# Input pieces, tile order, gates and bias rows of the mixer stage rearranged in a one-layer decoder kernel

### Which function is being tuned?

```python
proj = x @ w_in + b_in                       # 2048 -> 6 * 2048
xr, gr, ca, cg, g_rnn, g_conf = split(proj)
xr = causal_dwconv(xr, rnn_conv_w, rnn_conv_b)          # 4 taps
h = rg_lru(xr, w_a, b_a, w_x, b_x, lam)      # gates per block of 128, scan over all tokens
y_rnn = (h * gelu(gr)) @ w_rnn_out
c = causal_dwconv(ca * sigmoid(cg), conf_dw_w, conf_dw_b)   # 31 taps
c = silu(layer_norm(c, conf_ln_g, conf_ln_b))
y_conf = c @ w_conf_out + b_conf_out
merged = sigmoid(g_rnn) * y_rnn + sigmoid(g_conf) * y_conf
x = layer_norm(ALPHA * x + merged @ w_mix_out, ln1_g, ln1_b)
x = layer_norm(ALPHA * x + cross_attention(x, mem, w_q, w_k, w_v, w_o), ln2_g, ln2_b)
# PEER: each token takes 8 heads * 16 of 16384 experts, a row of peer_u and one of peer_v each
x = layer_norm(ALPHA * x + peer(x, w_q, sub_keys, peer_u, peer_v), ln3_g, ln3_b)
```

### What was edited?

- The four input tiles and the first `xr` tile are loaded and split in halves of 1024 columns (512 KB), with a semaphore for each half.
- The tiles have another order over the 16 steps: step 0 has two window tiles, `gr` and `grnn` tiles come earlier, steps 13 and 14 take cfo tiles 4 to 15, step 15 has one `rnn` tile.
- TensorE makes the gates before the last tile of a step, not in its middle.
- The bias rows of `grnn`, `gconf` and `out` are two rows of 4 KB in memory, added in PSUM by TensorE (`bias_row`), where they were broadcast to 128 partitions by DMA and added by VectorE. The four rows of the window tiles and the mask are stored repeated and read as plain blocks.
- The larger ring begins with the fifth `mix` tile, and `mem` and the norm rows are loaded ahead of that tile; `load_row` of `b_cg0` and `b_ca0` moves from step 0 to step 1, the softplus of `lam` from ahead of step 0 into it.
- The gathers and the norm rows are untouched.

```diff
--- before.py
+++ after.py
@@ -108,13 +108,12 @@
 
 def mixer_order():
 
-    names = ("cg0", "ca0"), ("cg1", "ca1"), ("gr", "grnn", "gconf", "rnn", "cfo")
-    window0, window1, squares = ([(n, k) for n in part for k in range(KC if part is names[2] else HK)] for part in names)
-    gr, grnn, gconf, rnn, cfo = (squares[i * KC:(i + 1) * KC] for i in range(5))
-    slots = [window0[:3], window0[3:10], window0[10:] + gr[:2], gr[2:5] + window1[:6], window1[6:12] + gr[5:7],
-             window1[12:] + gr[7:12], gr[12:] + grnn[:5], grnn[5:14], grnn[14:] + gconf[:7], gconf[7:],
-             rnn[:6], rnn[6:10], rnn[10:11] + cfo[:4], rnn[11:12] + cfo[4:8], rnn[12:13] + cfo[8:12], cfo[12:]]
-    return slots, rnn[13:]
+    window0, window1 = ([(n, k) for n in part for k in range(HK)] for part in (("cg0", "ca0"), ("cg1", "ca1")))
+    gr, grnn, gconf, rnn, cfo = ([(n, k) for k in range(KC)] for n in ("gr", "grnn", "gconf", "rnn", "cfo"))
+    slots = [window0[:2], window0[2:9], window0[9:], gr[:3] + window1[:6], window1[6:12] + gr[3:7],
+             window1[12:] + gr[7:14], gr[14:] + grnn[:6], grnn[6:14], grnn[14:] + gconf[:7], gconf[7:],
+             rnn[:5], rnn[5:9], rnn[9:11] + cfo[:4], rnn[11:12] + cfo[4:9], rnn[12:13] + cfo[9:], rnn[13:14]]
+    return slots, rnn[14:]
 
 
 SLOTS, REST = mixer_order()
@@ -125,7 +124,7 @@
 LATER += [(n, k) for n in ("v", "xo", "pq") for k in range(HK if n == "pq" else KC)]
 
 
-MORE_FROM = LATER[0]
+MORE_FROM = LATER[RING - 3]
 
 
 def load_order():
@@ -164,6 +163,7 @@
         square = [consts[:, k * P:(k + 1) * P] for k in range(5)]
         vec = sb("vec", [P, NCOLS])
         half_b = sb("half_b", [P, 2 * KC])
+        halves_of_p = sb("partition_halves", [2, P])
         decay = sb("decay", [P, 2 * KC])
         eps = sb("eps", [P, 1])
         stat = sb("stat", [P, 8])
@@ -229,6 +229,7 @@
 
         t1, t2, gfm = tm
         sp = [cst[:, k * KC:(k + 1) * KC] for k in range(8)]
+        twice = cst
         *cst_sum, conf_mean, conf_sd = (cstat[:, k * OWN:(k + 1) * OWN] for k in range(4))
 
         cwq, keys = cwin[:, 0:HALF], cwin[:, HALF:HALF + 2 * NK]
@@ -268,6 +269,9 @@
         gw_in = sem("gates_in")
         x96_made = sem("x_window_made")
         xr_half = sem("lru_input_half")
+        halves_in = sem("partition_halves_in")
+        w_piece = [sem(f"w_piece{s}") for s in range(2)]
+        x_piece = [sem(f"x_piece{i}") for i in range(8)]
         x_hi_made, x_lo_made = sem("x_hi_made"), sem("x_lo_made")
         w_hi_made, w_lo_made = sem("w_hi_made"), sem("w_lo_made")
         row_in = {n: sem(f"in_{n}") for n in ("b_cg0", "b_cg1", "b_ca0", "b_ca1") + ROWS[2:]}
@@ -285,7 +289,7 @@
             i = turn.pop(0)
             turn.append(i)
             place[t], before[t] = i, last.get(i)
-            nth[t] = nth[last[i]] + 1 if i in last else 1
+            nth[t] = (nth[last[i]] if i in last else 0) + (t[0] != "xw" and t != ("xr", 0))
             last[i] = t
 
         def tile(t):
@@ -304,19 +308,11 @@
         def load_row(eng, name, dst):
 
             if name[:-1] in row_names:
-                src = dram["rows"][ROWS.index(name[:-1])]
                 k = int(name[-1])
-                for n, start, w in ((OWN, 0, BANK), (HALO, BANK, M)):
-                    for b in range(P // n):
-                        part = src[k * HALF + b * w:k * HALF + (b + 1) * w]
-                        eng.dma_start(dst[b * n:(b + 1) * n, start:start + w], part.unsqueeze(0).to_broadcast([n, w]))\
-                           .then_inc(row_in[name], 16)
+                eng.dma_start(dst[:, 0:BANK + M], dram["window_rows"][2 * row_names.index(name[:-1]) + k])\
+                   .then_inc(row_in[name], 16)
                 return
-            src = dram["rows"][ROWS.index(name)]
-            for k in range(2):
-                eng.dma_start(dst[k * OWN:(k + 1) * OWN, :],
-                              src[k * HALF:(k + 1) * HALF].unsqueeze(0).to_broadcast([OWN, HALF]))\
-                   .then_inc(row_in[name], 16)
+            eng.dma_start(dst[0:2, :], dram["rows"][ROWS.index(name) - 2]).then_inc(row_in[name], 16)
 
         with nc.Block() as block:
             @block.sync
@@ -328,7 +324,7 @@
                         if place[t] >= RING:
                             sp.wait_ge(xr_half, 2 * KC)
                     elif old[0] == "xw":
-                        sp.wait_ge(x_lo_made, old[1] + 1)
+                        sp.wait_ge(x_lo_made, 2 * old[1] + 2)
                         sp.wait_ge(x96_made, old[1] + 1)
                     elif old[0] == "xr":
                         sp.wait_ge(w_lo_made, 2 * old[1] + 2)
@@ -337,22 +333,33 @@
                     n = dram[t[0]].shape[-1]
                     sp.dma_start(tile(t)[:, 0:n], dram[t[0]][t[1]]).then_inc(loaded[place[t]], 16)
 
+                def load_half(t, h, done):
+                    sp.dma_start(tile(t)[:, h * HALF:(h + 1) * HALF], dram[t[0]][t[1]][:, h * HALF:(h + 1) * HALF])\
+                      .then_inc(done, 16)
+
+                for h in range(2):
+                    load_half(("xw", 0), h, x_piece[h])
+                    load_half(("xr", 0), h, w_piece[h])
+                for q in range(1, 4):
+                    for h in range(2):
+                        load_half(("xw", q), h, x_piece[2 * q + h])
                 for t in order_a:
-                    load(t)
+                    if t[0] != "xw" and t != ("xr", 0):
+                        load(t)
                     if t == ("xw", 3):
                         sp.dma_start(vec[:, :], dram["vecs"]).then_inc(vec_in, 16)
-                        sp.dma_start(mask[:, :], dram["mask"].to_broadcast([P, SEQ])).then_inc(mask_in, 16)
+                        sp.dma_start(mask[:, :], dram["mask"]).then_inc(mask_in, 16)
                         sp.dma_start(gw[:, :], dram["gates_w"][0]).then_inc(gw_in, 16)
                     if t == ("xr", 1):
                         sp.dma_start(consts[:, :], dram["consts"]).then_inc(const_in, 16)
-                    if t == ("rnn", KC - 1):
-
+                        sp.dma_start(halves_of_p[:, :], dram["partition_halves"]).then_inc(halves_in, 16)
+                for t in order_b:
+                    if t == MORE_FROM:
                         sp.wait_ge(xr_half, 2 * KC)
                         sp.dma_start(mem[:, :].rearrange("p (m n) -> p m n", m=2),
                                      dram["mem"].rearrange("(m p) n -> p m n", p=P)).then_inc(mem_in, 16)
                         sp.dma_start(ln_rows[:, :], dram["ln_rows"]).then_inc(ln_in, 16)
                         sp.dma_start(row_pick[:, :], dram["ln_row_pick"]).then_inc(ln_in, 16)
-                for t in order_b:
                     load(t)
                     if t == ("pq", 0):
                         sp.dma_start(keys, dram["keys"]).then_inc(keys_in, 16)
@@ -376,7 +383,8 @@
                 pool.memset(xp[:, 0:RNN_K - 1], 0.0).then_inc(G.sem, G.mark("pad"))
 
                 for q in range(4):
-                    in_ring(pool, ("xw", q))
+                    for h in range(2):
+                        pool.wait_ge(x_piece[2 * q + h], 16)
                     pool.tensor_copy(x96[:, q * 4 * WIN:(q + 1) * 4 * WIN].rearrange("p (k t) -> p k t", t=WIN),
                                      tile(("xw", q))[:, :].rearrange("p (k t) -> p k t", t=SEQ)[:, :, SEQ - WIN:])\
                         .then_inc(x96_made, 1)
@@ -417,6 +425,14 @@
                             ins = pe.matmul(psum[k * OWN:(k + 1) * OWN, 2 * p + b, :], lhs_k,
                                             tile(t)[:, k * w + b * BANK:k * w + (b + 1) * BANK], start=first, stop=last)
                     ins.then_inc(tile_used.sem, tile_used.mark(t))
+
+                def bias_row(name, row, pick, p):
+
+                    pe.wait_ge(row_in[name], 16)
+                    for b in range(2):
+                        ins = pe.matmul(psum[:, 2 * p + b, :], pick, row[0:2, b * BANK:(b + 1) * BANK],
+                                        start=False, stop=True)
+                    ins.then_inc(E.sem, E.mark(f"biased_{name}"))
 
                 def window_tile(t):
 
@@ -453,8 +469,8 @@
                     pe.wait_ge(w_lo_made, 2 * c + s + 1)
                     for k in range(HK):
                         kk = s * HK + k
-                        if c == 0 and k % 4 == 0:
-                            pe.wait_ge(x_lo_made, kk // 4 + 1)
+                        if c == 0 and k % 2 == 0:
+                            pe.wait_ge(x_lo_made, kk // 2 + 1)
                         wh, wl = w_hi[s][:, k * P:(k + 1) * P], w_lo[s][:, k * P:(k + 1) * P]
                         xh, xl = x_hi[:, kk * SEQ:(kk + 1) * SEQ], x_lo[:, kk * SEQ:(kk + 1) * SEQ]
                         pe.matmul(xr_bank, wh, xh, start=kk == 0, stop=False)
@@ -491,7 +507,7 @@
 
                 def lru_out(k):
 
-                    pe.wait_ge(V.sem, V.at("grnn"))
+                    pe.wait_ge(A.sem, A.at("th_rnn"))
```

(146 more changed lines are left out.)

### What does the profiler show before the change?

One profiled execution on the slowest core, in us unless ns is written; L12 is line 12 of the kernel. 1 busy time (PEld: TensorE's weight loads), 2 busy tenths in 40 slices (PEclk: granted clock), 3 DMA queues, 4 the chain that ended last, 5 costly groups with the idle time before them and its releaser, 6 DMA issues.

```text
span 1163.6 us, 11506 instructions; the slowest of 8 cores (1156.1 to 1163.6 us)
## 1 busy us (share of the span) xinstructions
PE 946.5 (81%) x4712; PEld 448.6 (39%) x4712; DVE 518.0 (45%) x899; ACT 212.4 (18%) x285; POOL 129.3 (11%) x148
## 2 busy tenths in 40 slices
PE   4799999999889999898679996825999768666665
PEld 3455455555445556333126531712434322111111
DVE  4334478778774743401001000489999870000001
ACT  4334133433234553300001100110000000000000
POOL 1000000000000000000000010042334322322310
PEclk9999999999999999898999999766555658999999
DMA  9998799999999989999999999899999999999996
GB/s 261 314 320 276 240 327 330 335 331 333 339 323 348 311 291 311 321 349 345 335 347 340 335 342 339 271 324 345 344 320 347 344 326 343 345 331 340 346 327 239
DMA packets 54852, 376.26 MB, mean 323 GB/s; under 512 B 6392, under 2 KB 7032, under 8 KB 10000
## 3 DMA queue, kind: packets, MB, share of 16 engines
q1 hardware_dynamic: 33328, 235.80, 60.4%
q0 software_dynamic: 18432, 134.23, 33.9%
q10 hardware_dynamic: 3040, 5.51, 1.8%
HBM read 373.94 MB, written 0.52 MB: 322 GB/s over the span
## 4 chain that ended last, share of the span: by engine, by line
DMA 40%; PE 37%; DVE 12%; issue 7%; ACT 3%; ACTq 1%; SPq 0%; POOL 0%; DVEq 0%; POOLq 0%
DMA ring<-d_peer_v,expert_rows 16%; PE psum L417 8%; DMA ring<-d_peer_u,expert_rows 6%; PE psum L460 4%; PE psum L461 4%; PE psum L462 4%; PE psum L430 4%; DMA ring<-d_cg 3%; DMA ring<-d_k 3%; DMA ring<-d_xo 3%; DMA ring<-d_q 3%; DMA ring<-d_mix 2%; PE psum L646 2%; DVE work L1407 2%; DMA ring<-d_rnn 2%
## 5 line engine op out<-in xcount | busy, mean ns | idle before, releaser
L767 PE MATMUL psum<-ring,act_spread 128*64 128x512 f32 x512 | 124.7, 612 | 64.5 <-DMA ring<-d_peer_v,expert_rows 64.5
L750 PE MATMUL psum<-x_rows,pick_row 128*128 128x512 f32 x256 | 140.9, 681 | 22.6 <-DVE work L1407 22.2
L1407 DVE SCALAR_TENSOR_TENSOR work<-ring,psum 128x1024 f32<-128x1024 f32 x128 | 148.0, 1218 | 13.1 <-DMA ring<-d_peer_u,expert_rows 11.5
L460 PE MATMUL psum<-x_hi,w_hi 128*128 128x512 f32 x256 | 103.1, 403 | 16.0 <-DVE w_lo L1008 14.1
L417 PE MATMUL psum<-ring,work 128*64 128x512 f32 x384 | 92.8, 622 | 25.4 <-DMA ring<-d_xo 10.7
L1246 DVE SCALAR_TENSOR_TENSOR residual<-residual,psum 128x1024 f32<-128x1024 f32 x3 | 3.7, 1221 | 244.8 <-PE psum L767 194.3
L461 PE MATMUL psum<-x_lo,w_hi 128*128 128x512 f32 x256 | 101.1, 395 | 0.0
L462 PE MATMUL psum<-x_hi,w_lo 128*128 128x512 f32 x256 | 101.0, 395 | 0.0
L750 PEld LDWEIGHTS psum<-x_rows,pick_row 128*128 128x128 f32 x256 | 62.4, 301 | 100.0 <-DVE work L1407 98.4
L417 PE MATMUL psum<-ring,x_window 128*64 128x512 f32 x384 | 87.5, 598 | 10.1 <-DMA ring<-d_gconf 6.3
L767 PEld LDWEIGHTS psum<-ring,act_spread 128*64 128x64 f32 x512 | 32.2, 138 | 157.5 <-DMA ring<-d_peer_v,expert_rows 109.0
(11 more groups left out here) (226 smaller groups left out, 1047.3 us busy)
## 6 DMA issues: line engine op xcount, KB each, us to landing
ring<-d_xr SPq DMA_DIRECT2D x16, 1024.0 KB, 14.6
ring<-d_cg SPq DMA_DIRECT2D x16, 1024.0 KB, 17.9
ring<-d_ca SPq DMA_DIRECT2D x16, 1024.0 KB, 13.9
ring<-d_gr SPq DMA_DIRECT2D x16, 1024.0 KB, 10.8
ring<-d_grnn SPq DMA_DIRECT2D x16, 1024.0 KB, 12.0
ring<-d_gconf SPq DMA_DIRECT2D x16, 1024.0 KB, 17.4
ring<-d_rnn SPq DMA_DIRECT2D x16, 1024.0 KB, 16.1
ring<-d_cfo SPq DMA_DIRECT2D x16, 1024.0 KB, 10.3
```

What stands on the lines that cost most here:

```text
L460: pe.matmul(xr_bank, wh, xh, start=kk == 0, stop=False)
L750: ins = pe.matmul(psum[:, 2 + 2 * (i % 3) + b, :], pick[:, t * QUAD:(t + PARTS) * QUAD], x_rows[:, k * HALF + b * BANK:k * HALF + (b + 1) ...
L767: ins = pe.matmul(psum[k * OWN:(k + 1) * OWN, b, :], spread[:, n * OWN:(n + 1) * OWN], ring[g % SLOTS_ALL][:, k * HALF + b * BANK:k * HALF ...
L1407: dve.scalar_tensor_tensor(junk[k][:, :], ring[t % SLOTS_ALL][:, k * HALF:(k + 1) * HALF], 1.0, pair(1 + i % 3), ALU.mult, ALU.mult, accum ...
```

### How long did it take before?

| what | before |
|---|---|
| time, median of 3 (lowest to highest) | 1193.67 us (1192.04 to 1198.3) |
| span of the profiled execution, slowest core | 1163.6 us (cores 1156.1 to 1163.6) |
| TensorE matmul busy | 946.5 us, 81% |
| VectorE / ScalarE / GpSimd busy | 518.0 / 212.4 / 129.3 us |
| moved by DMA | 376.26 MB, mean 323 GB/s |
| chain that ended last | DMA 40%, PE 37%, DVE 12%, issue 7% |

### Did it help?

Slower: a run takes 1.4% more time than it did.

| | before | after |
|---|---|---|
| time, median (lowest to highest) | 1192.86 us (1189.07 to 1198.3) | 1211.89 us (1210.63 to 1213.58) |
| ratio, 95% interval | | 1.0143 (1.0111 to 1.0175) |
| span of the profiled execution, slowest core | 1163.6 us | 1209.0 us |
| moved by DMA | 376.26 MB, 323 GB/s | 374.72 MB, 310 GB/s |
| TensorE matmul busy, slowest core | 946.5 us | 1004.7 us |

What follows compares the result with a forecast made beforehand. Transfers were taken to set the kernel, with TensorE having to start earlier or the ring to hold more before 480 us. Gains of 6 + 3 + 5 + 2 less 4 made 12 us: 1182 us, range 1170 to 1195.

Steps and rivals of the forecast that it cites:

- The sum: Whole kernel: 6 us start, 3 bytes, 5 late steps, 2 tile order, less 4 lost, making 12 us gained.
- rival of the slow side: Gates last and four later cfo tiles eat the 12 us and 6 more, 1200 us; chance of slower 0.10.
- gates last holding up the recurrence: In each of 16 steps, the recurrence's second half moves into the next chunk's evacuation, 1 us lost per step.
- the later cfo tiles holding back the larger ring: Late in the mixer, four later cfo tiles (7.8 us) delay the release of the larger ring.
- The start: Step 0: second input chunk starts near 40 instead of 48.65 us, with one tile less behind it; 6 us gained.
- The bytes: Bias rows: three broadcasts of 512 KB become 8 KB each; 1.5 MB is 4.5 us, of which 3 are counted.
- The gaps in the transfers: Mixer: of 7.5 us empty after 390 us some 5 go; tile order fills perhaps 2 at 120 to 150 us.
- The late mix tiles' wait: Late steps: four mix tiles may load before the 10.8 us wait for the last input chunk, within the 5 us gain.
- A bias product: TensorE: three bias products at 1.91 us each, as a norm row, two in steps that wait for transfers anyway.
- The bare gates wait of step 15: Steps 0 and 15: the wait for the gates is left uncovered, counted with the bias products as 4 us lost.
- 4 us of losses: TensorE: three bias products plus a bare gates wait in steps 0 and 15, 4 us lost together.

Runs made afterwards that it cites:

- the first four experiments: Kernel after with low parts zero, gates in the middle, old tile order, or start of before: 1177.86, 1177.04, 1202.0 and 1224.19 us.

### Why was the prediction wrong?

**Main cause.** The change was forecast to take 12 us away, to 1182 us, and took 1211.9 us where the kernel before took 1192.9 us. TensorE's granted clock fell to 0.81 in stretches of some 160 us in the mixer, the first 490 us, where TensorE sets the pace. On the slowest core of after it was at 0.81 from 59 to 219 and from 321 to 482 us. 160 us at 0.81 hold some 130 us of full-clock work, so by this estimate a stretch can cost up to 30 us. In the trace `mix`, the first matrix behind the mixer, ended 18 to 28 us later than on the same core before with one such stretch (543 to 551 us) and 45 to 60 us later with two (569 to 579 us); before, it ended at 518 to 527 us. The kernel before had no such stretch in its profiled execution, and its four executions took 1189 to 1198 us. That a fall of the clock has this effect was shown inside one execution of one kernel (after, with the input and the first weight tile loaded whole and a third window tile in the first step): four cores with a stretch at 0.81 from about 42 to 202 us ended `mix` at 545 to 548 us and the program at 1179 to 1197 us, two undisturbed cores at 521 and 525 and at 1161 and 1171 us.

The Trainium skill, TensorE: Matmul & The Clock Gate, Part 1, describes a peak-current limiter that takes a die to 13/16 of the clock and holds it while the load lasts. 13/16 is 0.8125 and agrees with the 0.81 of the stretches; the die doesn't, since here pairs of cores fell, 6 and 7 without 4 and 5 of the same die. Nor does the hold: the first stretch of core 2 ended at 219 us, with TensorE busy without a gap from 60 to 240 us.

**The step that failed.** The sum took TensorE's work at the durations of the trace before, where the clock was 1.00 in the mixer but for the moment after a pause. The prediction named no rival in which the clock changes; the runs showed 0.81 in its place, for 155 to 321 of the first 490 us on each core of after. Its rival of the slow side was another, gates last holding up the recurrence and the later cfo tiles holding back the larger ring, at 1200 us. The runs speak against the first: with the gates in the middle the kernel took 1196.8 us, beside 1191.7 us of the kernel after on the same chip, and gates last alone in the kernel before took 1195.1 us where before took 1197.4. The second doesn't show: with the low parts zero and the clock whole in the mixer, the order of after ended `mix` at 519 to 523 us.

**What held and what did not, term by term.**

- The start was to gain 6 us. The second input chunk began at 46.5 us before and at 39.3 us after, the mean of eight cores each, 7.2 us gained.
- The bytes were to fall by 1.5 MB. The ScalarE queue moved 5.51 MB before and 3.96 MB after.
- The gaps in the transfers were to be filled by some 7 us. With the low parts zero and the clock whole, the DMA share of one core was 0.96 and 0.98 in 60 to 240 and 240 to 480 us, against 0.93 and 0.96 before, which is 0.03 x 180 + 0.02 x 240 = 10 us. By bytes it is less: in 480 us the eight cores moved 152.9 MB on average, 151.5 before, and 1.4 MB more are 4 us at 340 GB/s, with the earlier start in them. The late mix tiles' wait of 30.64 us at the end of `mix` is gone from the chain.
- A bias product was put at 1.91 us and took 1.91 us at the full clock. The bare gates wait of step 15, which the prediction had in its 4 us of losses, was 5.6 us. Not foreseen: TensorE also waited 0.6 to 2.7 us for the row of b_grnn to land, once.
- The sum of 12 us as a whole is not borne out. Where the clock was whole in the profile, with the low parts zero, the executions gained 0.46%, some 5 us, beside the kernel before on the same chip, and their shortest was 8.0 us below the shortest of before (1170.3 and 1178.3 us). The fewer bytes and the 1.4 MB together are a lead of 9 us at 480 us, an estimate at 340 GB/s. In one execution of after, cores 6 and 7 (mean clock 0.896 and 0.892) ended at 1143.5 and 1151.4 us, 12.8 and 12.2 us ahead of the same cores of before; but in another, cores 0 and 1 at clocks of 0.885 and 0.902 ended 8.9 us behind and 4.7 us ahead of theirs, and other pairs were slow in both. Which term was too large isn't shown.
- On a chip where the kernel after has short stretches at 0.81, mostly 9 to 27 us in each step on one core, the change gained some 4 us in each of two comparisons (ratios 0.9966 and 0.9965, 0.9936 to 0.9996 and 0.994 to 0.9991).

**What stays open.** Why the kernel after has the long stretches in its profile on the first chip and the kernel before does not. The kernel before is not free of disturbance everywhere: on the chip of the first four experiments, where a stretch lasts 160 us too, 6 of its 19 executions took 1208 to 1243 us, with mean clocks down to 0.79 on single pairs of cores; none of them was profiled. Neither the input loaded whole nor the old tile order alone keeps the stretches away (both had cores at 0.81 from 36 to 43 us on, on that chip).

The times there do point at gates last. Counting executions above 1186 us, there were 10 of 11 in the two kernels with gates last and full operands (the input loaded whole, the old tile order), against 4 of 10 with the gates in the middle and 6 of 19 in the kernel before, which has them in the middle as well; with gates last and the low parts zero there were 4 of 10. These are few executions on one chip, only one of each of the edited kernels was profiled, and gates last in the kernel before changed little on the chip with short stretches, so it is a suspicion and not shown. A possible reading is that TensorE has fewer pauses: core 2 waited 9.6 us in 7 places for the gates' operands and 4.3 us for gconf tiles up to 490 us before, and for neither after. That is argued from the waits and not shown, and two stretches began only 4 to 8 us after TensorE had waited 2.5 us for a window tile. The kernel after was not run on a second chip where the stretches last 160 us, which is the run that is missing.

### What carries over to other kernels?

Ahead of a change that packs TensorE more tightly on all eight cores, the sum needs a case in which its clock falls: read the granted clock of every stretch in which TensorE sets the pace, and price a fall to 0.81 there (18 to 30 us for each 160 us here); where transfers set the pace, the same fall cost under 10 us. When a change comes out on the wrong side, compare the cores of one run by their clock and by a milestone such as the end of a stage before blaming the order of work. Profile more than one execution, and count the long ones of both kernels: one profile without a stretch doesn't say that a kernel is free of them. A ratio measured on one chip can have another sign on the next: 1.0143 here, 0.9966 there.

### What did the runs show of the hardware?

- The granted clock has a third level, 0.81, beside 1.00 and 0.50. It came to pairs of neighbouring cores at once (0 and 1, 2 and 3, 4 and 5, 6 and 7), within 0.5 us of each other, each counted from the start of its own span.
- How long it lasts differs by chip: some 160 us (159 to 163 us in the kernel after) on the first one and on that of the first four experiments; on the second chip mostly 9 to 27 us in the mixer on core 2 and 15 us on cores 4 to 7, where it came back in almost every step.
- It began at no one place. In the kernel after it was 7 us after an input chunk of 48 matmuls of 128 x 512 ended at 52 us (core 2), in the midst of window tiles, and on core 6 it was 8 us after such a chunk ended at 184 us. With the old tile order it began at 36 us, during the first gates, and with the input loaded whole at 42 us, in the midst of such a chunk.
- From its first to its last start such a chunk took 10.8 us at 1.00 and 12.4 to 12.5 us at 0.81 (core 2 of after).
- With one operand zero in two of three products of these chunks, the time at 0.81 was 291 us in the mean of the eight cores, as without the zeros, and the time of the kernel was 3.1 us shorter.
